# Another order of the first transfers: weights piece by piece, four raw places, twenty warm-up products

## The diff under test

Weight pieces are stored one after the other in memory (before, the eight pieces of one partition lay side by side). The raw places for pieces go from three to four, in one ring of five places with the later blocks; the fifth place shares its memory with a tile of x. The core's own rows `xo` are requested after piece 4 and no longer before it, the masks after block 1 and no longer before piece 5, block 2 before row tile 2. The warm-up has twenty products. ScalarE and VectorE take their work in another order: the own norm moves behind pieces 6 and 7, `x_high(2)` and `x_low(2)` move behind the key root and key norm of tile 0.

```diff
--- before.py
+++ after.py
@@ -71,12 +71,12 @@
 W_FIRST = CHUNKS[0][1]
 
 HALVES = [(slice(0, HD), slice(HD, P)), (slice(HD, P), slice(0, HD))]
-WARM = 12
+WARM = 20
 QUAD = 32
 MASKS = P + NS + P
 K_NEW_IN = 6
-RAW = 3
-SLOTS = RAW + 2
+SLOTS = 5
+RAW = SLOTS - 1
 
 
 def build(nc, x_tiles, x_rows, x_own, w_kvf, w_blocks, w_outs, small, squares, masks,
@@ -185,18 +185,18 @@
         kn = put("kn", [P, 2, AD], F32)
         keys_end = spot[0]
 
-        w_raw = put("w_raw", [P, RAW, KVF], F32)
         ring_at = spot[0]
-        ring = put("ring", [P, SLOTS - RAW, KD * P], F32)
+        ring = put("ring", [P, SLOTS, KVF], F32)
+        side_at = spot[0]
         spot[0] += 2 * KD * P * 4
 
-        early, _ = region(ring_at + KD * P * 4, spot[0])
+        early, _ = region(ring_at + RAW * KVF * 4, spot[0])
         xr1 = early("xr1", [P, KD * P], F32)
         xo = early("xo", [P, KD, OC], F32)
-        sample_p, _ = region(ring_at + 2 * KD * P * 4, spot[0])
+        sample_p, _ = region(side_at, spot[0])
         p_s = sample_p("p_s", [P, PAST], F32)
         pt_s = sample_p("pt_s", [P, PB, P], F32)
-        o_s = region(ring_at + 2 * KD * P * 4)[0]("o_s", [P, P], F32)
+        o_s = region(side_at)[0]("o_s", [P, P], F32)
         first = spot[0]
 
         put, spot = region(first)
@@ -209,9 +209,9 @@
         xt = put("xt", [P, DM], F32)
         neg_ct = put("neg_ct", [P, SEQ], F32R)
         run = put("run", [P, 2, CJ + PB, NH], F32)
+        p_sn = region(spot[0])[0]("p_sn", [P, NS], F32)
         u_c = put("u_c", [P, PB, NH], F32)
         neg_c = put("neg_c", [P, PB, NH], F32)
-        p_sn = put("p_sn", [P, NS], F32)
         pt_sn = put("pt_sn", [P, P], F32)
         k_out = k_sq
 
@@ -366,8 +366,7 @@
 
         def item(kind, m):
 
-            i = slot(ITEMS.index((kind, m)))
-            return w_raw[:, i, 0:KD * P] if i < RAW else ring[:, i - RAW, :]
+            return ring[:, slot(ITEMS.index((kind, m))), 0:KD * P]
 
         def item_ready(kind, m):
 
@@ -427,16 +426,16 @@
             def load_w(k):
                 if k >= RAW:
                     sp.wait_ge(w_low_made, k - RAW + 1)
-                sp.dma_start(w_raw[:, k % RAW, :], w_kvf[:, k, :]).then_inc(raw_loaded[k % RAW], 16)
+                sp.dma_start(ring[:, k % RAW, :], w_kvf[k]).then_inc(raw_loaded[k % RAW], 16)
 
             def load_item(n):
                 i = slot(n)
                 if n >= SLOTS:
                     sp.wait_ge(*item_spent(n - SLOTS))
-                elif i < RAW:
-                    sp.wait_ge(w_low_made, KD)
-                elif i == RAW + 1:
+                elif i == RAW:
                     sp.wait_ge(x_low_made, 2)
+                else:
+                    sp.wait_ge(w_low_made, KD - RAW + i + 1)
                 sp.dma_start(item(*ITEMS[n]), w_blocks[n]).then_inc(block_loaded[i], 16)
 
             sp.dma_start(small_f[:, :], small).then_inc(small_loaded, 16)
@@ -448,11 +447,10 @@
             load_w(2)
             load_x_part(1, XK, KD, x_loaded[1])
             load_w(3)
+            load_w(4)
             sp.dma_start(xo[:, :, :], x_own).then_inc(xo_loaded, 16)
-            load_w(4)
+            load_w(5)
             sp.dma_start(squares_f[:, :], squares).then_inc(consts_loaded, 16)
-            sp.dma_start(masks_f[:, :], masks).then_inc(consts_loaded, 16)
-            load_w(5)
             load_xt(0)
             load_w(6)
             load_w(7)
@@ -460,9 +458,11 @@
             load_x(2)
             load_xt(1)
             load_item(1)
+            sp.dma_start(masks_f[:, :], masks).then_inc(consts_loaded, 16)
+            load_item(2)
             load_xt(2)
             sp.dma_start(lf[:, NEW + 1:NB, :], cached_lf).then_inc(cache_lf_loaded, 16)
-            for n in range(2, 5):
+            for n in range(3, 5):
                 load_item(n)
             load_x(3)
             load_item(5)
@@ -540,7 +540,7 @@
 
             def w_high(k, c0=0, c1=KVF):
                 act.wait_ge(raw_loaded[k % RAW], 16 * (k // RAW + 1))
-                act.activation(w_hi[:, k, c0:c1], w_raw[:, k % RAW, c0:c1], ACT.Copy, scale=gx[:, k:k + 1]).then_inc(
+                act.activation(w_hi[:, k, c0:c1], ring[:, k % RAW, c0:c1], ACT.Copy, scale=gx[:, k:k + 1]).then_inc(
                     w_high_made if c1 == KVF else w_first_high, 1)
 
             def tok(p):
@@ -611,20 +611,20 @@
             w_high(2)
             x_high(1)
             w_high(3)
+            w_high(4)
             act.wait_ge(xo_loaded, 16)
             act.activation(own_sq, xo[:, :, :], ACT.Square).then_inc(own_squared, 1)
-            w_high(4)
             w_high(5)
+            tok(0)
+            w_high(6)
             act.wait_ge(own_summed, 1)
             act.activation(r_own[:, :], ps[:, 6, 0:OC], ACT.Sqrt, scale=1.0 / DM, bias=eps_c[:, :]).then_inc(own_rooted, 1)
-            tok(0)
-            for k in range(6, KD):
-                w_high(k)
+            w_high(7)
             tok(1)
             square_a(0)
             square_b(0)
+            k_root(0)
             x_high(2)
-            k_root(0)
             take_vf(0)
             square_a(1)
             square_b(1)
@@ -836,7 +836,7 @@
             def w_lower(k, c0=0, c1=KVF):
                 high, low, n = (w_high_made, w_low_made, k + 1) if c1 == KVF else (w_first_high, w_first_low, 1)
                 dve.wait_ge(high, n)
-                dve.scalar_tensor_tensor(out=w_lo[:, k, c0:c1], in0=w_raw[:, k % RAW, c0:c1], scalar=gx[:, k:k + 1],
+                dve.scalar_tensor_tensor(out=w_lo[:, k, c0:c1], in0=ring[:, k % RAW, c0:c1], scalar=gx[:, k:k + 1],
                                          in1=w_hi[:, k, c0:c1].bitcast(F32), op0=ALU.mult, op1=ALU.subtract).then_inc(low, 1)
 
             def tok(p):
@@ -940,24 +940,23 @@
 
             link(dve.tensor_scalar(gq_new[:, :], gq[:, :], HD ** -0.5, None, ALU.mult))
             dve.tensor_tensor(gq_prompt[:, :], gq_new[:, :], gk[:, :], ALU.mult)
-            for k in range(4, 6):
-                w_lower(k)
+            w_lower(4)
+            w_lower(5)
+            tok(0)
+            w_lower(6)
             dve.wait_ge(own_rooted, 1)
             link(dve.reciprocal(r_own[:, :], r_own[:, :]))
-            own_norm(0, 3)
-            w_lower(6)
-            own_norm(3, KD)
             w_lower(7)
-            tok(0)
+            own_norm(0, KD)
             tok(1)
+            k_sum(0)
+            k_norm(0)
+            x_low(2)
             dve.wait_ge(consts_loaded, 32)
             dve.tensor_copy(ident_b[:, :], ident)
             dve.tensor_copy(future_b[:, :], masks_f[:, 0:P])
             dve.tensor_copy(mask_s_b[:, :], masks_f[:, P:P + NS])
             dve.tensor_copy(sel_s[:, :], masks_f[:, P + NS:MASKS]).then_inc(consts_made, 1)
-            k_sum(0)
-            x_low(2)
-            k_norm(0)
             k_sum(1)
             k_norm(1)
             take_block(0)
@@ -1271,7 +1270,7 @@
                         m = chunk(p, c, k)
                         if k == KD - 1:
                             m.then_inc(chunk_made, 1)
-                if k == 3:
+                if k == 4:
 
                     pe.wait_ge(own_folded, 3)
                     pe.matmul(ps[:, 6, 0:OC], ones_f[:, :], own_sq[:, 0, :], start=True, stop=True).then_inc(own_summed, 1)
@@ -1574,7 +1573,7 @@
     q, z32 = np.arange(P), np.float32(0)
     hidden = np.float32(-1e30)
     shared = {
-        "w_kvf": by_row_block(np.concatenate([w[:, AD:3 * AD], w[:, f0:f0 + NH]], axis=1)),
+        "w_kvf": np.concatenate([w[:, AD:3 * AD], w[:, f0:f0 + NH]], axis=1).reshape(KD, P, KVF),
         "w_blocks": np.stack([pieces[kind][m].reshape(P, KD * P) for kind, m in ITEMS]),
         "w_outs": np.stack(out_blocks).reshape(NOUT, P, KD * P),
         "cached_lf": a["cache_logf"][0, 0].reshape(PB, P, NH).transpose(1, 0, 2),
```

## The program it belongs to

```python
h = rmsnorm(x, norm_g)
q, k, v, g_a, f_pre, cb, cc, ch, g_c = split(h @ w_in)
q, k = rmsnorm(q, q_g), rmsnorm(k, k_g)          # per head
c = cumsum(log_sigmoid(f_pre + b_f))
att = softmax(q @ k.T / sqrt(64) + c_t - c_s, causal) @ v
z = cb * conv3(cc * ch)
out = x + concat(rmsnorm(att, att_g) * silu(g_a), rmsnorm(z, conv_g) * silu(g_c)) @ w_out
```

## The kernel as it stood

| what | us |
|---|---|
| time, median of 3 | 212.97 |
| profiled execution, its own time | 211.99 |
| its span on the slowest core (core 6) | 210.2 |
| TensorE matmul busy | 199.1 (95%) |
| VectorE busy | 107.7 (51%) |
| ScalarE busy | 92.6 (44%) |
| mean granted TensorE clock, cores | 0.984 to 0.992 |

### One profiled run, no edit

One profiled execution on the slowest core, in us unless ns is written; L12 is line 12 of the kernel. 1 busy time (PEld: TensorE's weight loads), 2 busy tenths in 40 slices (PEclk: granted clock), 3 DMA queues, 4 the chain that ended last, 5 costly groups with the idle time before them and its releaser, 6 DMA issues.

```text
span 210.2 us, 3884 instructions; the slowest of 8 cores (208.0 to 210.2 us)
## 1 busy us (share of the span) xinstructions
PE 199.1 (95%) x1569; PEld 190.0 (90%) x1569; DVE 107.7 (51%) x259; ACT 92.6 (44%) x171; POOL 14.0 (7%) x34
## 2 busy tenths in 40 slices
PE   8199999899999999999999999999999889999994
PEld 7199999899999999999979999999998778888993
DVE  0286582833636643398432245105466669769342
ACT  2374563653671642422141817306375467526400
POOL 4003100000000000000000001100012000000033
PEclk9669999999999999999999999999999999999999
DMA  6989895599755345163409973069358990000003
GB/s 118 280 245 302 253 263 228 163 309 366 271 193 161 87 140 218 56 203 122 177 9 300 289 296 111 0 200 363 106 143 226 285 374 23 3 0 0 3 0 109
DMA packets 12673, 36.76 MB, mean 175 GB/s; under 512 B 1776, under 2 KB 3952, under 8 KB 12656
## 3 DMA queue, kind: packets, MB, share of 16 engines
q1 hardware_dynamic: 12656, 36.53, 54.8%
HBM read 35.15 MB, written 1.37 MB: 174 GB/s over the span
## 4 chain that ended last, share of the span: by engine, by line
PE 78%; DMA 13%; DVE 3%; ACT 3%; SPq 1%; issue 1%; POOLq 0%; ACTq 0%
PE ps L1234 20%; PE ps L1193 11%; PE ps L1195 11%; PE ps L1194 11%; DMA xt<-in_x_rows 8%; PE ps L1479 7%; DMA w_raw<-in_w_kvf 5%; PE ps L1465 4%; PE ps L1454 4%; PE ps L1224 2%; PE ps L1434 1%; ACT xt L550 1%; PE ps L1343 1%; PE ps L1436 1%; PE ps L1311 1%; PE ps L1438 1%
## 5 line engine op out<-in xcount | busy, mean ns | idle before, releaser
L1193 PE MATMUL ps<-w_hi,xh 128*128 128x320 f32 (+1 forms) x192 | 64.3, 335 | 5.4 <-DVE xh L834 4.6
L1194 PE MATMUL ps<-w_lo,xh 128*128 128x320 f32 (+1 forms) x192 | 62.0, 323 | 0.0
L1195 PE MATMUL ps<-w_hi,xh 128*128 128x320 f32 (+1 forms) x192 | 62.0, 323 | 0.0
L1193 PEld LDWEIGHTS ps<-w_hi,xh 128*128 128x128 f32 x192 | 36.7, 191 | 7.0 <-issue 4.9
L1194 PEld LDWEIGHTS ps<-w_lo,xh 128*128 128x128 f32 x192 | 36.8, 192 | 0.0
L1195 PEld LDWEIGHTS ps<-w_hi,xh 128*128 128x128 f32 x192 | 36.7, 191 | 0.0
L1234 PE MATMUL ps<-ho,w_raw 128*128 128x140 f32 (+1 forms) x224 | 29.1, 283 | 0.0
L1234 PEld LDWEIGHTS ps<-ho,w_raw 128*128 128x128 f32 x224 | 28.1, 189 | 0.2 <-issue 0.2
L1234 PE MATMUL ps<-ho,ring 128*128 128x140 f32 (+1 forms) x160 | 20.5, 283 | 0.0
L1234 PEld LDWEIGHTS ps<-ho,ring 128*128 128x128 f32 x160 | 20.0, 189 | 0.0
L839 DVE SCALAR_TENSOR_TENSOR w_lo<-w_raw,small_f,w_hi 128x1032 fp32r<-128x1032 f32 (+2 forms) x9 | 10.6, 1174 | 13.2 <-ACT w_hi L543 13.2
(11 more groups left out here) (211 smaller groups left out, 259.8 us busy)
## 6 DMA issues: line engine op xcount, KB each, us to landing
w_raw<-in_w_blocks SPq DMA_DIRECT2D x18, 512.0 KB, 7.5
ring<-in_w_blocks SPq DMA_DIRECT2D x14, 512.0 KB, 6.7
w_raw<-in_w_kvf SPq DMA_DIRECT2D x8, 516.0 KB, 7.7
xt<-in_x_rows SPq DMA_DIRECT2D x8, 512.0 KB, 6.6
outs<-in_w_outs SPq DMA_DIRECT2D x8, 512.0 KB, 11.0
xr<-in_x_tiles SPq DMA_DIRECT2D x6, 512.0 KB, 6.3
xr<-in_x_tiles SPq DMA_DIRECT2D x2, 384.0 KB, 8.7
xo<-in_x_own SPq DMA_DIRECT2D x1, 568.0 KB, 6.5
```

Source lines behind the costliest of these rows:

```text
L1193: pe.matmul(out, a_hi, b_hi_, start=first, stop=False)
L1194: pe.matmul(out, a_hi, b_lo_, start=False, stop=False)
L1195: return pe.matmul(out, a_lo, b_hi_, start=False, stop=last)
```

## Expected

In the first 40 us weights, input tiles and clock bound TensorE, then supply. Third tile's start, 41.1 less 1.7, gives 39.4 us, a gain of 0.9 us, plus possible tenths from whole-piece reads: 211.9 us, range 210.9 to 213.2.

## Timing with the edit

Change in run time: -0.91%.

The kernel after takes 210.80 us (median of 4 runs, 210.72 to 211.55) against 212.92 us before; the ratio is 0.9909 (95% interval 0.988 to 0.9939), so about 0.9% faster. The same kernel run again on another chip gave 211.75 against 213.13 us, a ratio of 0.9941 (0.9923 to 0.996).

The account below looks back on a forecast made before the run.

Parts of the forecast that it names:

- "faster" at 0.68: Whole kernel: faster by over 0.2%, chance 0.68; within 0.2% had 0.19, slower by over 0.2% had 0.13.
- What the opening saves reaches the end whole: After 41 us TensorE waits only 1.7 us, so savings or losses in the opening reach the end nearly whole.
- The clock holds, worth up to 2 us of matrix work, until supply binds: Opening: twenty warm-up products end near 8.2 us, clock most likely holds, worth up to 2 us; then supply binds.
- The two-tile phase ends about 1.2 us earlier, as piece 4 comes sooner: Fourth raw place and own rows (568 KB, about 2 us) behind the fifth piece bring piece 4 sooner; phase ends 1.2 us earlier.
- The third tile's chain: From second row tile's landing (35.02 us) through x's lower half and key normalisation to third tile: start 39.4, from 40.30.
- the forecast sum: Second row tile's landing: masks leaving the queue (0.6 us) plus filled idle DMA time (about 1.1 us), 1.7 us earlier.
- The key norm ahead of the lower half of x: Third tile's chain: normalisation, 1.4 us of work, goes first; with landing unmoved the tile starts at about 41.1, from 40.30.
- The way to slower: Row tile lands no earlier, TensorE waits behind reordered VectorE work: 213.8 us; slower by over 0.2% had chance 0.13.
- some tenths: Whole-piece reads of weights from memory could add some tenths of a us to the 0.9 us gain.

## Review

### Why the prediction was right in its direction and short in its size

The forecast was 211.9 us (210.9 to 213.2) and "faster" at 0.68; measured were 210.80 us against 212.92, and on a second chip 211.75 against 213.13. The direction was right. The forecast gain, 1.07 us, is half of the 2.12 us measured first and three quarters of the 1.38 us measured on the second chip; the first median lies 0.1 us below the range.

**Main cause.** The change is faster because the data of the opening reach the core that is served last sooner: its first weights and tiles, and the row tiles on which its third tile waits. With the order of transfers and the four raw places alone the kernel took 211.75 us against 212.41 (ratio 0.9964, 0.9945 to 0.9983). With the memory layout added it took 211.08 (0.9940, 0.9917 to 0.9962), and on the second chip 211.36 against 213.13 (0.9919, 0.9902 to 0.9936). With the warm-up left at twelve, that is at least the whole gain of the change on that chip (0.9941 with twenty). Two readings of the profiles fit the two parts. The latest core starts its first useful product at 10.15 to 10.62 us in the four profiles with the old layout, and at 9.31 to 10.17 in the seven with the new one. The first row tile is asked for at 16.2 to 16.7 us on the mean of the cores in the profiles with the old order, and at 13.6 to 14.4 in those with the new one.

**What the opening saves reaches the end whole: right.** From the start of the third tile to the end a core takes 169.8 to 170.0 us before, and 169.9 to 170.2 after on all cores but one, with 171.0.

**The clock holds, worth up to 2 us of matrix work, until supply binds: the clock held, and the time did not fall.** The mean granted clock rose from 0.987 to 0.997 with twenty products. But the warm-up alone made the kernel 0.4% slower (213.10 against 212.41 us, 1.0019 to 1.0063), and beside the other parts it gained nothing (211.75 us with, 211.36 without). The trace before already shows why it need not gain, in two cores that the forecast did not compare. Windows of cores 1 and 3 before:

```profile
core 1: us, PE busy (x) PEld busy (x) DVE busy (x) ACT busy (x) POOL busy (x), PEclk, DMA share, GB/s
4.00:12.00 8.00, 4.85 (x22) 4.29 (x22) 2.90 (x5) 3.87 (x6) 0.00 (x0) 0.74 0.95 268
12.00:20.00 8.00, 8.00 (x45) 8.00 (x45) 5.50 (x8) 5.41 (x6) 2.10 (x2) 0.84 1.01 315
...
core 3: us, PE busy (x) PEld busy (x) DVE busy (x) ACT busy (x) POOL busy (x), PEclk, DMA share, GB/s
4.00:12.00 8.00, 5.55 (x25) 5.02 (x25) 2.85 (x5) 3.10 (x5) 0.00 (x0) 0.88 0.96 243
12.00:20.00 8.00, 8.00 (x48) 8.00 (x48) 5.26 (x7) 6.01 (x6) 1.49 (x2) 0.90 1.02 335
```

Core 1 runs at half speed, 1.2 GHz, from 8 us or sooner to past 14 us, core 3 only from about 10.1 to 13.6 us. They start the first useful product at 8.59 and 8.62 us. The 37th starts at 17.29 and 16.48 us, so the clock has put core 3 ahead by 0.81 us. Yet both end the two-tile phase, in which the first two tiles go through the weight pieces, at 34.50 and 34.46 us: core 3 gives its lead back between 20 and 30 us, piece by piece. The kernel with nothing but the twenty products shows one such place outright: on core 6, at a full clock, TensorE was 1.18 us ahead of the same core of the kernel before after 45 products, then stood 1.00 us waiting for the folded squares of the own rows, and ended the phase at 36.10 us against 35.62. Of the clock itself the Trainium skill's TensorE: Matmul & The Clock Gate ("What's actually happening") says that throttled is the default and activity releases it. The trace agrees: the clock before fell to 0.50 in the idle stretch behind the warm-up and came back under load at about 14 us.

**The two-tile phase ends about 1.2 us earlier, as piece 4 comes sooner: the size right, the path another on the slowest core.** The first own block, which follows that phase, starts at 34.57 us on the slowest core after and at 35.62 on the slowest before, 1.05 us; the mean over the cores is 33.71 against 35.13, 1.42 us. But the slowest core before did not wait for piece 4: its TensorE is busy for 8.00 of the 8 us from 12 to 20 and for 7.99 from 20 to 28. Of its 1.05 us, 0.82 come from the first useful product, which starts at 9.08 in place of 9.90 us; on the mean of the cores that start moved by 0.60 us.

**The third tile's chain: right in size on the slowest core, not in what moved the landing.** The second row tile was forecast to land 1.7 us earlier, because the masks leave the queue ahead of it and idle DMA time is filled; it landed at 33.53 in place of 35.02, 1.5 us. On these two cores the flights of the row tiles did not get shorter, though. Before, the first of them stood in the chain that ended last as

```profile
16.09 9.76 DMA xt<-in_x_rows
```

and the second flew 7.97 us, 17.73 us together; after, the two took 9.50 and 8.22 us, 17.72 together. What moved is the first request, from 16.09 to 14.62 us, 1.47 us. It stands behind the request of piece 5, which waits for a free raw place: with three places until the low part of piece 2 is made, with four until that of piece 1. So the forecast sum came out with another term in it, by luck. The key norm ahead of the lower half of x was to cost 0.8 us; the way from the landing to the third tile grew from 5.28 to 6.03 us, 0.75. The start was forecast at 39.4 and came at 39.56. The way to slower, a landing that does not move, did not come about.

**The step that was mis-sized.** Reading each weight piece from one stretch of memory was put at "some tenths", of which the sum kept about 0.2 us, and one core of one profile stood for the time of the slowest of eight. That layout alone brought 0.49 us (212.64 against 213.13, an interval that just takes in no gain), and 0.67 us beside the new order (211.08 against 211.75). It did little for the mean core (209.57 and 209.59 us in spans without and with it alone) and brought the slowest one from 211.33 to 210.86 us. The time is that of the slowest core, so evening the cores counts in full. The twenty products, which the sum put at no cost, worked the other way: by 0.4% alone, and by about 0.2% beside the other parts, there with intervals that overlap.

Open stay how the order's part divides between the fourth raw place, the late own rows and masks, and the order on ScalarE and VectorE, which no run separates, and why the longer warm-up makes the slowest core later.

### What to carry to other kernels

Where a metric is the slowest of several cores, compare the cores of one trace before pricing a change: two that differ in clock and agree in time, or differ in rate and in time, are a first sign of which of the two binds, to be tested by a run. Keeping the clock up pays only where the operands are there; here the waits took back what it gave, and by itself it cost 0.4%. More landing places in the queue's way, and pieces that lie in one stretch of memory, moved the core that was served last, and with it the time.

### What the runs showed of the hardware that was not expected

Of two neighbouring cores one is early where the other is late. Over 18 executions of the kernel before on one chip, the spans of cores 0 and 1, 2 and 3, 4 and 5, 6 and 7 are correlated at -0.83 on the mean, and all other pairs of cores at -0.01; over 27 on another chip at -0.64 and 0.0. Which of the two loses changes from execution to execution. The Trainium skill's HBM Reference ("Specifications (TRN2)") says that the two cores of a pair share a memory domain, with about 358 GB/s for each when both stream. Here neither core of a pair reached that share from 12 to 20 us, and the two need not draw alike: cores 6 and 7 drew 268 and 324 GB/s before, 324 and 325 after. In all four pairs of the profile before, the slower core draws less from 12 to 28 us. That the one takes rate from the other is likely by this, and not shown.

The split between the two depends on the memory layout. With the eight pieces of a partition side by side (rows of 4,128 bytes, 33,024 bytes apart) the faster and slower core of a pair differ by 2.29 us on the mean, with each piece in one stretch by 1.08 us, and the correlation falls from -0.83 to -0.06 (11 executions). Why it does so, the runs do not show.
